# Feed-forward products by kind instead of by unit, attention queries in 512-column products, and a reordered start, in a two-block float32 kernel

## What was changed

Four things. (1) `pairs_still` is split into `high_products` and `low_products`; in `up(j)` PE makes the high products of gate and val, then the low products of gate and val, and the broadcast of the root moves from ahead of gate's low products to among val's (ahead of them all in feed-forward 0 and 1, after five of them in 2). (2) The eight query units of the sliding attention use these two functions; ACT copies the right half of the bank into `ffn_low`, DVE adds it before its scaling. (3) In the front, the transposes of gate columns and the broadcast of the root change places; the second turn after b = 4 (block 2) moves to after b = 5; ACT's rounding of unit 5 moves ahead of its wait for the broadcast, `refill(ba)` moves from step b = 1 to right after the copy of the root, the masks from b = 2 to b = 7. (4) Five instead of eight transposes of x's first half stand ahead of the second half's; the other three are mixed in among those.

```diff
-        def pairs_still(pe, n, bank, on_the_way=None, at=0):
...
+        def high_products(pe, n, bank, xs=0):
             pe.wait_ge(hi_ready, n.u + 1)
+            for k in range(KD):
+                pe.matmul(bank[:, 0:2 * SEQ], whi[:, n.s, k * P:k * P + P], xpair[:, xs + k, :], start=k == 0, stop=False)
+
+        def low_products(pe, n, bank, on_the_way=None, at=0, xs=0):
+            pe.wait_ge(lo_ready, n.u + 1)
             for k in range(KD):
                 if on_the_way and k == at:
                     on_the_way()
+                mm = pe.matmul(bank[:, 0:SEQ], wlo[:, n.s, k * P:k * P + P], xhi[:, xs + k, :], start=False, stop=k == KD - 1)
+            mm.then_inc(unit_done, 1)
...
-                    pairs_still(pe, ffn_unit(f, j, i, what), ffn_bank(j, half), None if half else on_the_way, 0 if conv else 5)
+                    high_products(pe, ffn_unit(f, j, i, what), ffn_bank(j, half))
+                for half, what in enumerate(("gate", "val")):
+                    low_products(pe, ffn_unit(f, j, i, what), ffn_bank(j, half), on_the_way if half else None, 0 if conv else 5)
...
-                    weights_still(pe, unit(BASE["qk"] + b), [proj_bank(b)[:, 0:SEQ]], KD, 0, turn_gates if b == 1 else None)
-                if b == 1:
-                    pe.wait_ge(CV.root, 1)
+                    weights_still(pe, unit(BASE["qk"] + b), [proj_bank(b)[:, 0:SEQ]], KD, 0, spread_root if b == 1 else None, 7)
+                if b == 0:
+                    pe.wait_ge(GT.copied, 1)
                     for t in range(NT):
...
-                if b == 4:
-                    turn_block(pe, 1)
-                if b >= 3:
-                    turn_block(pe, 0 if b == 3 else b - 2)
+                if 3 <= b < 6:
+                    turn_block(pe, b - 3)
+                if b >= 5:
+                    turn_block(pe, b - 2)
...
                 if b == 1:
-                    refill(act, BASE["ba"])
                     refill(act, BASE["qk"])
-                if b == 2:
+                if b == 7:
                     masks(act)
...
-                    weights_still(pe, unit(BASE["wq"] + n), [ps[n % 2][:, 0:SEQ]], KD, 8)
+                    high_products(pe, unit(BASE["wq"] + n), ps[n % 2], xs=8)
+                    low_products(pe, unit(BASE["wq"] + n), ps[n % 2], xs=8)
...
                 if n < 8:
+                    act.wait_ge(unit_done, BASE["wq"] + n + 1)
+                    if n >= 2:
+                        act.wait_ge(SW.copied, n + 1)
+                    act.activation(ffn_low[:, n % 2, :], ps[n % 2][:, SEQ:2 * SEQ], ACT.Copy).then_inc(SW.low, 1)
                     refill(act, BASE["wq"] + n)
...
-                dve.wait_ge(unit_done, BASE["wq"] + b + 1)
+                dve.wait_ge(SW.low, b + 1)
+                dve_link(dve.tensor_tensor(ps[b % 2][:, 0:SEQ], ps[b % 2][:, 0:SEQ], ffn_low[:, b % 2, :], ALU.add))
...
-            for k in range(KD):
-                pe.transpose(ps[k][:, 0:P], resid[:, 0, k * P:k * P + P], ident)
+            for k in range(5):
+                turn_first(0, k)
             pe.wait_ge(IN.x1, 16)
             for k in range(KD):
-                pe.transpose(ps[k][:, P:SEQ], resid[:, 1, k * P:k * P + P], ident).then_inc(TR.turned, 1)
+                turn_first(1, k).then_inc(TR.turned, 1)
+                if k + 5 < KD:
+                    turn_first(0, k + 5)
...
-            act.activation(small[:, 16:32], small[:, 16:32], ACT.Exp).then_inc(GT.rates, 1)
             gates_copy(act)
             round_unit(act, unit(4))
+            act.activation(small[:, 16:32], small[:, 16:32], ACT.Exp).then_inc(GT.rates, 1)
+            round_unit(act, unit(5))
             act.wait_ge(CV.bcast, 1)
             act.activation(rbc[:], ps[6][:, 0:SEQ], ACT.Copy).then_inc(CV.root_copied, 1)
-            round_unit(act, unit(5))
+            refill(act, BASE["ba"])
```

More of the change, by code:

```diff
@@ L195, in both @@
             return nc.tensor.matmul(bank[:, 0:SEQ], w_lo, xhi[:, k, :], start=False, stop=False)
-        def pairs_still(pe, n, bank, on_the_way=None, at=0):
-            def high(k):
-                return pe.matmul(bank[:, 0:2 * SEQ], whi[:, n.s, k * P:k * P + P], xpair[:, k, :], start=k == 0, stop=k == KD - 1)
+        def high_products(pe, n, bank, xs=0):
             pe.wait_ge(hi_ready, n.u + 1)
-            for k in range(KD - 1):
-                high(k)
+            for k in range(KD):
+                pe.matmul(bank[:, 0:2 * SEQ], whi[:, n.s, k * P:k * P + P], xpair[:, xs + k, :], start=k == 0, stop=False)
+        def low_products(pe, n, bank, on_the_way=None, at=0, xs=0):
+            pe.wait_ge(lo_ready, n.u + 1)
             for k in range(KD):
@@ L207, in pairs_still, with weights_still @@
                     on_the_way()
[L208 to L213, removed]
+                mm = pe.matmul(bank[:, 0:SEQ], wlo[:, n.s, k * P:k * P + P], xhi[:, xs + k, :], start=False, stop=k == KD - 1)
+            mm.then_inc(unit_done, 1)
+        def weights_still(pe, n, outs, kts, xs, on_the_way=None, at=2):
             pe.wait_ge(lo_ready, n.u + 1)
@@ L224, in weights_still @@
                     i += 1
-                    if on_the_way and i == 2:
+                    if on_the_way and i == at:
                         on_the_way()
@@ L824, in qk_pe, with spread_root @@
             mm.then_inc(unit_done, 1)
-            def turn_gates():
-                pe.wait_ge(GT.copied, 1)
+            def spread_root():
+                pe.wait_ge(CV.root, 1)
                 for t in range(NT):
-                    mm = pe.transpose(ps[7][:, t * 32:t * 32 + 32], cba[0:32, t * P:t * P + P], ident[0:32, 0:32])
-                mm.then_inc(GT.ba, 1)
+                    mm = pe.matmul(ps[6][:, t * P:t * P + P], root_of("a")[:, t:t + 1].broadcast_to([P, P]), ident,
+                                   start=True, stop=True)
+                mm.then_inc(CV.bcast, 1)
             for b in range(16):
@@ L847, in qk_pe @@
                 else:
-                    weights_still(pe, unit(BASE["qk"] + b), [proj_bank(b)[:, 0:SEQ]], KD, 0, turn_gates if b == 1 else None)
-                if b == 1:
-                    pe.wait_ge(CV.root, 1)
+                    weights_still(pe, unit(BASE["qk"] + b), [proj_bank(b)[:, 0:SEQ]], KD, 0, spread_root if b == 1 else None, 7)
+                if b == 0:
+                    pe.wait_ge(GT.copied, 1)
                     for t in range(NT):
-                        mm = pe.matmul(ps[6][:, t * P:t * P + P], root_of("a")[:, t:t + 1].broadcast_to([P, P]), ident,
-                                       start=True, stop=True)
-                    mm.then_inc(CV.bcast, 1)
+                        mm = pe.transpose(ps[7][:, t * 32:t * 32 + 32], cba[0:32, t * P:t * P + P], ident[0:32, 0:32])
+                    mm.then_inc(GT.ba, 1)
                 if b == 6:
@@ L1548, in swa_bank @@
             return ps[2 + b % 2 if b < 6 else 4 + b % 2]
-        SW = sems("swa", "bias rows cleared copied copied_v")
+        SW = sems("swa", "bias rows cleared low copied copied_v")
         AT = sems("attn", "scores maxed exps turned pt_copied outs normed hi lo")
@@ L2482, in start_pe, with turn_first @@
             pe.wait_ge(IN.x0, 16)
-            for k in range(KD):
-                pe.transpose(ps[k][:, 0:P], resid[:, 0, k * P:k * P + P], ident)
+            def turn_first(t, k):
+                return pe.transpose(ps[k][:, t * P:t * P + P], resid[:, t, k * P:k * P + P], ident)
+            for k in range(5):
+                turn_first(0, k)
             pe.wait_ge(IN.x1, 16)
             for k in range(KD):
-                pe.transpose(ps[k][:, P:SEQ], resid[:, 1, k * P:k * P + P], ident).then_inc(TR.turned, 1)
+                turn_first(1, k).then_inc(TR.turned, 1)
+                if k + 5 < KD:
+                    turn_first(0, k + 5)
         def start_act(act):
```

## What the kernel has to compute

```
hn  = rmsnorm(h, a_norm_w)                      # front: x is the input here
qkv = silu(causal_dwconv(hn @ w_in[:, :4096], conv_w))    # width 4
b,a = hn @ w_in[:, 6144:6176]                   # 32 gate columns
...                                             # gated delta rule, output projection

def conv_gated_mlp(hn, w_up, conv_w, conv_b, w_down):     # feed-forward 0 and 1
    gate, val = split(causal_dwconv(hn @ w_up, conv_w, conv_b))   # width 3
    return (silu(gate) * val) @ w_down          # 1024 -> 2 x 2816 -> 1024

q = hn @ w_q                                    # 16 heads of 64; sliding window of 128
s = q k^T + bias, masked; softmax with a sink; o = p v; o @ w_o
...                                             # second block, whose feed-forward (2) has no convolution:
f = (silu(h @ w_gate) * (h @ w_up)) @ w_down
```

## Baseline

| | us |
|---|---|
| median of 3 runs | 1174.02 (1173.6 to 1174.33) |
| profiled execution, its own time | 1174.0 |
| its span, from the first to the last instruction | 1171.9 |
| PE busy (share of the span) | 1158.4 (99%) |
| ACT, DVE, POOL busy | 735.5, 614.0, 869.1 |
| mean granted TensorE clock | 0.998 |

### Its profile

How to read it: one execution, slowest core, us unless ns; L and a number is a source line. 1 busy time by engine, 2 the same in 40 slices (tenths; PEclk the granted TensorE clock), 3 DMA queues, 4 the chain that set the end, 5 groups by cost and what they waited for, 6 DMA issues and landing times.

```text
span 1171.9 us, 21463 instructions
## 1 busy us (share of the span) xinstructions
PE 1158.4 (99%) x7040; PEld 1004.5 (86%) x7040; DVE 614.0 (52%) x1638; ACT 735.5 (63%) x1440; POOL 869.1 (74%) x374
## 2 busy tenths in 40 slices
PE   8999999999999999999999999999999999999997
PEld 7998899888888889878888888988798888888886
DVE  5667767536655566447655555291362426323234
ACT  6777677656766667757766667664375546655453
POOL 5846744377988887637988889878778465988883
PEclk9999999999999999999999999999999999999999
DMA  7678522256766566525665565666557343666550
GB/s 290 193 151 202 179 89 92 72 180 198 251 187 195 188 190 186 172 64 162 215 197 188 188 197 163 198 191 204 160 164 233 107 145 126 214 195 193 187 179 37
DMA packets 60776, 202.84 MB, mean 173 GB/s; under 512 B 6160, under 2 KB 12560, under 8 KB 60576
## 3 DMA queue, kind: packets, MB, share of 16 engines
q1 hardware_dynamic: 53424, 193.37, 51.8%
q10 hardware_dynamic: 7280, 8.52, 4.0%
HBM read 197.67 MB, written 4.19 MB: 172 GB/s over the span
## 4 chain that ended last, share of the span: by engine, by line
PE 96%; DVE 2%; ACT 1%; issue 1%; DMA 0%; DVEq 0%; ACTq 0%
PE bank L185 18%; PE bank L187 17%; PE bank L186 17%; PE solve L200 10%; PE bank L200 9%; PE solve L210 5%; PE bank L210 5%; PE bank L1007 1%; PE solve L1021 1%; PE bank L1593 1%; PE bank L194 1%; PE bank L1616 1%; PE solve L1602 0%; PE bank L1899 0%; PE bank L1900 0%
## 5 line engine op out<-in xcount | busy, mean ns | idle before, releaser
L169 POOL TENSOR_TENSOR wlo<-raw,whi 128x1024 fp32r<-128x1024 f32 x361 | 860.0, 2410 | 279.0 <-ACT whi L165 275.7
L165 ACT ACTIVATE whi<-raw 128x1024 fp32r<-128x1024 f32 x361 | 379.5, 1057 | 124.9 <-PE bank L187 122.7
L185 PE MATMUL bank<-whi,xpair 128*128 128x512 f32 (+2 forms) x456 | 178.4, 391 | 0.1
L187 PE MATMUL bank<-whi,xpair 128*128 128x512 f32 (+2 forms) x456 | 173.9, 381 | 0.0
L186 PE MATMUL bank<-wlo,xpair 128*128 128x512 f32 (+2 forms) x456 | 173.8, 381 | 0.0
L200 PE MATMUL solve<-xpair,whi 128*128 128x512 f32 x528 | 137.3, 392 | 0.2
L200 PE MATMUL bank<-xpair,whi 128*128 128x512 f32 x480 | 124.6, 391 | 0.0
L185 PE MATMUL bank<-xpair,whi 128*128 128x256 f32 (+1 forms) x408 | 120.7, 296 | 0.9 <-issue 0.5
L186 PE MATMUL bank<-xpair,whi 128*128 128x256 f32 (+1 forms) x408 | 116.0, 284 | 0.0
L187 PE MATMUL bank<-xpair,wlo 128*128 128x256 f32 (+1 forms) x408 | 116.0, 284 | 0.0
L200 PEld LDWEIGHTS solve<-xpair,whi 128*128 128x128 f32 x528 | 97.0, 189 | 18.3 <-issue 1.0
(11 more groups left out here) (460 smaller groups left out, 1870.3 us busy)
## 6 DMA issues: line engine op xcount, KB each, us to landing
raw<-in_stream SPq DMA_DIRECT2D x363, 512.0 KB, 3.5
band_scratch<-band ACTq DMA_DIRECT2D x1, 3072.0 KB, 36.3
area<-band_scratch ACTq DMA_DIRECT2D x2, 1024.0 KB, 8.2
resid<-in_x SPq DMA_DIRECT2D x2, 512.0 KB, 4.8
scr<-in_row_b_gate ACTq DMA_DIRECT2D x1, 1024.0 KB, 4.9
out<-resid SPq DMA_DIRECT2D x4, 256.0 KB, 2.0
tab<-in_tabs SPq DMA_DIRECT2D x1, 640.0 KB, 7.0
area<-in_row_final ACTq DMA_DIRECT2D x1, 512.0 KB, 4.5
```

The source lines that it names most:

```text
L165: act.activation(whi[:, n.s, :], raw[:, n.s, :], ACT.Copy).then_inc(hi_ready, 1)
L169: pool.tensor_tensor(wlo[:, n.s, :], raw[:, n.s, :], whi[:, n.s, :].bitcast(F32), ALU.subtract).then_inc(lo_ready, 1)
L185: nc.tensor.matmul(out_ap, a_hi, b_hi, start=start, stop=False)
L187: return nc.tensor.matmul(out_ap, a_lo, b_hi, start=False, stop=stop)
```

## A guess before measuring

PE, busy 99% of the span, was taken as the bound, so new waits are paid in full. -2.5 + 3.5 + 3.5 + 2.8 + 0.2 = +7.5, with one clock fall +8.95: 1174.02 to 1183.0 us, range 1178 to 1187.5.

## On the chip

Run time went up by 0.74%.

| | before | after |
|---|---|---|
| median, us | 1173.81 (4 runs beside these) | 1182.57 (1181.1 to 1182.71, 4 runs) |
| ratio to before, 95% interval | | 1.0074 (1.0061 to 1.0086) |
| profiled execution, its span | 1174.0, 1171.9 | 1182.48, 1180.3 |

What follows compares the result with a forecast made beforehand.

Steps and rivals of the forecast that it cites:

- The late broadcast: Feed-forward starts: broadcast in up(1) 3.03 us later, so up(2) waits on tile 0's banks: +3.5, +3.5, +2.8 us.
- val's second stop: Start of up(2): val's high products wait again for val's bank, 0.95 us in feed-forward 0 and 1, 0.85 in 2.
- Rival (d): Feed-forward starts: the delayed broadcast is hidden, only front and queries count: 1171.7 us; chance 0.10.
- The front: Block 2's 2.49 us wait and slow clock go, block 3's turn waits 1.75 us for DVE's copy: -2.5 us.
- rival (b): Front wins nothing: new wait brings the slow clock again, chain moves by 0.7 us alone: 1185.5 us; chance 0.08.
- The clock: Over the new waits in front and feed-forwards, one fall to half clock, 1.45 us; bounds 0 and three (4.4 us).
- The grouping in the steady tiles: Other feed-forward tiles: gate finishes 1.84 us later, costed at nothing; up to 1.84 us per tile without cover.
- rival (e): Steady feed-forward tiles: gate's late finish starves the ring, 0.2 us for 66 tiles, 1196 us; chance 0.05.
- The queries: Sliding attention: eight query units 0.08 us shorter each, -0.6 us, against one 0.8 us wait: +0.2 us.
- The wait of the weights' turn: Sliding attention: PE's turn of the first weights waits about 0.8 us, behind later maxima and normalise.
- Rival (c): Attention loses 1.0 us in five more steps as ACT sends exponentials late: about 1188 us; chance 0.07.

Runs made afterwards that it cites:

- kept_busy_half: Kernel after plus unread identity matmuls ahead of PE's waits (8 in the front, 10 and 2 in feed-forward 0 and 1, 7 and 2 in 2): 1179.79 us.
- late_root_only: Kernel before with only the broadcast of the root moved from among gate's low products to among val's, products in old order: 1182.13 us, ratio 1.0072.
- early_root: Kernel after with the broadcast of the root moved back among val's high products: 1172.68 us, ratio 0.9989 to before.
- turn_later: Kernel after with the front's turns caught up after b = 8 instead of b = 5: 1178.99 us, ratio 1.0044 to before.
- grouping_only: Kernel before with products grouped by kind in all feed-forwards and the broadcast among val's high products: 1173.5 us, ratio 0.9998.
- front_only: Kernel before with only the changed kernel's front (transposes, broadcast, turns, roundings, masks): 1171.71 us, ratio 0.9985.

## Afterwards

### Why the prediction was right

**The late broadcast.** The step that carried the forecast held. One group of four small matmuls, moved by some 3 us, delays ACT's copy, DVE's scaling of tile 0 and the last reading of its banks, and up(2) stops. The waits of 2.43, 2.43 and 1.81 us were forecast as 2.5, 2.5 and 1.95; val's second stop as 0.95 and measured 0.99 us in feed-forward 0, where the clock stayed up, and 0.98 in feed-forward 1 of kept_busy_half. late_root_only shows the cause by itself (+8.5 us, of which 6.0 are its three waits) and early_root its removal (-9.9 us). Rival (d), which hid the broadcast, falls with both.

**The front.** A wait took the place of the one removed, where it was said: block 3's turn started at 31.93 (forecast 31.9) after 2.03 us (forecast 1.75), behind the copy that moved with its chain; that the copy sets it is shown by turn_later, which asks for it later and loses the wait. What was not counted here is that half clock followed: 4.70 us from there to the product after the turns, against 3.19. So -2.5 became -0.95. This profiled execution did half of what rival (b) says, the new wait bringing the slow clock again; the other half, a chain that moves by 0.7 us only, did not happen (1.76 us, 29.29 to 27.53).

**The clock.** The term that was mis-sized most: one fall, 1.45 us, was entered, within bounds of none and three. Three came. From the rows they cost 4.70 - 3.19 = 1.5 us in the front; 5.12 us against 3.68 + 0.98 (the second stop at val, hidden here), so 0.5 us, in feed-forward 1; and 5.54 against 3.68 + the 0.85 forecast for val's stop, so 1.0 us, in feed-forward 2. These make 3.0 us, and kept_busy_half measured 2.8.

**The grouping in the steady tiles.** Entered at 0, measured as a small gain. From one tile's gate to the next's 8.28 or 8.29 us pass, where 8.30 or 8.31 stood before. These are the starts of two tiles in the kernel after, and of two in the kernel before:

```profile
326.44 3.79 PE L201 MATMUL solve<-xpair,whi 128*128 128x512 f32 x16
...
334.72 3.79 PE L201 MATMUL bank<-xpair,whi 128*128 128x512 f32 x16
```
```profile
324.15 1.75 PE L200 MATMUL solve<-xpair,whi 128*128 128x512 f32 x7
...
332.46 1.75 PE L200 MATMUL bank<-xpair,whi 128*128 128x512 f32 x7
```

Over 13 or 14 tiles of each feed-forward the mean falls from 8.307 to 8.287 us, 0.02 us a tile, and for 66 tiles 1.3 us; grouping_only, whose feed-forwards come out even although PE waits 0.6 us in two of them, fits that. Gate's late finish starved nothing, as rival (e) would have had it. How the change of order saves 0.02 us was not tried.

**The queries.** A unit takes 2.79 us (470.28 to 473.07 below) against 2.88, where 2.80 was forecast. The Trainium skill, page "TensorE: Matmul & The Clock Gate", section "Back-to-back issue gap", gives N / 2.4 + 2.5 ns as the gap of an isolated matmul; by it a unit would save an estimated 0.02 us in place of the 0.09 measured. The trace does not agree, and the measurement decides. The wait of the weights' turn was forecast too long, 0.8 us against 0.16, so the stretch came out at -0.2 instead of +0.2 us:

```profile
470.28 2.00 PE L201 MATMUL bank<-xpair,whi 128*128 128x512 f32 x8
472.12 1.11 PE L209 MATMUL bank<-xpair,wlo 128*128 128x256 f32 x8
473.07 2.00 PE L201 MATMUL bank<-xpair,whi 128*128 128x512 f32 x8
...
483.89 0.88 PE L1602 MATMUL solve<-tab,area 128*128 128x128 f32 x6 [0.16 <-DVE area L1735]
```
```profile
480.68 0.43 DVE L1710 TENSOR_TENSOR bank<-bank,area 128x256 f32<-128x256 f32 x1 [2.20 <-ACT area L1682]
...
481.49 0.28 DVE L1721 CUSTOM_DVE_ANT_0 area<-bank,area 128x129 f32<-128x129 f32 x1
```

The whole stretch starts 2.00 us later than before (468.28 to 470.28), so maxima(1) at 481.49 are 0.46 us late by themselves (479.03 in the earlier trace rows), not 1.0. ACT's copy of unit 2 started where its rounding had stood before (480.29, that is 478.22 of the earlier trace rows and 2.07), because the first exponentials ahead of it were late by 0.17 us alone (478.51 in the kernel after, 476.34 before) and not by the 0.55 forecast:

```profile
478.51 0.41 ACT L1663 ACTIVATE area<-area,att_stat 128x129 f32<-128x129 f32 x1 [1.12 <-DVE att_stat L1721]
...
480.29 0.36 ACT L1682 ACTIVATE area<-bank 128x256 f32<-128x256 f32 x1
```
```profile
476.34 0.40 ACT L1662 ACTIVATE area<-area,att_stat 128x129 f32<-128x129 f32 x1 [0.99 <-DVE att_stat L1715]
```

Rival (c) is out.

**The sum.** With the errors put in, and the waits at the 9.8 us forecast, -2.5 + 9.8 - 0.2 - 1.3 + 3.0 = +8.8 us, against 8.76 between the medians and 8.48 between the last matmuls of the two traces; the idle rows and val's stops make the waits 9.5 rather than 9.8, so the sum holds to some 0.3 us. That the forecast of +8.95 came so near was luck: the two errors, 1.5 us of clock too little and 1.7 us of gains not entered, cancelled. One piece of its arithmetic doesn't add up: case d's chance of 0.10 is divided into 0.08 and 0.05.

### What to carry to other kernels

Before a small product is moved behind large ones, look up who waits for it in order, with all that is queued behind that waiter, and then when the buffer that they read is wanted again: the room there (0.5 and 1.08 us here) decides, not the size of what was moved. A wait that is removed by asking later uncovers the next one that hangs on the same chain, so the catch-up belongs where the producer is ahead, as after b = 8 here. A new order can be right for the steady part and wrong for the first tiles, whose buffers have no slack yet; both can be had by leaving those in the old order.

### What the runs showed of the hardware

Waits of like length were followed by half clock in one place and not in another: 2.43 us in feed-forward 1 was, 2.43 us in feed-forward 0 was not, though the instructions are the same. The front's wait of 2.49 us was in the profile of before and was not in that of late_root_only, where the front is unchanged. The runs of one kernel differ in the same way. Those of early_root lie in two groups, three at 1171.2 to 1171.3 and eight at 1172.6 to 1172.9, which is 1.4 us apart and about what one fall in the front costs; the profiled one, at 1171.19, has none there, and in front_only the profiled one, at 1173.13, has it. The mean granted clock on record fits for each run: 0.999 or 1.000 in the three fast runs of early_root and 0.997 or 0.998 in the eight others, 0.999 in eight of front_only and 0.998 in its three others. That mean also takes in the stretch behind the last matmul, so that the clock makes the whole difference is shown for the two profiles and argued for the rest. The five runs of kept_busy_half, without long waits, lie within 0.06 us. What decides whether a wait brings the low clock stays open.

A float32 product of 128 x 128 with the identity, used as a plain matmul, was recorded as two of 0.11 us each, twice what the fillers had been priced at.
